# State-space layer of a two-block network: B, C and step units read ahead of x, with turns and B-by-C products between units

**Profile.** One profiled execution on the slowest core, in us unless ns is written; L12 is line 12 of the kernel. 1 busy time (PEld: TensorE's weight loads), 2 busy tenths in 40 slices (PEclk: granted clock), 3 DMA queues, 4 the chain that ended last, 5 costly groups with the idle time before them and its releaser, 6 DMA issues.

```text
span 3060.1 us, 61776 instructions
## 1 busy us (share of the span) xinstructions
PE 2890.5 (94%) x24756; PEld 2772.1 (91%) x24756; DVE 2267.7 (74%) x3614; ACT 1404.9 (46%) x2279; POOL 398.1 (13%) x430
## 2 busy tenths in 40 slices
PE   5999999999999999999999999699989899999898
PEld 5999887899999988779999999599978899999898
DVE  7999565578878775556787888589867688777654
ACT  3446533444444563444444445544677344444342
POOL 0025001010200210200102012001026201102002
PEclk9999999999999999999999999799989899999899
DMA  9995302459968641125787885189522388676353
GB/s 342 350 373 158 124 9 97 131 191 326 335 232 283 214 152 64 54 72 186 255 319 263 312 324 170 58 309 327 186 82 72 132 302 322 235 261 212 111 186 131
DMA packets 172725, 632.19 MB, mean 207 GB/s; under 512 B 19169, under 2 KB 19553, under 8 KB 172001
## 3 DMA queue, kind: packets, MB, share of 16 engines
q1 hardware_dynamic: 123696, 450.79, 42.0%
q10 hardware_dynamic: 48816, 178.41, 16.9%
HBM read 628.07 MB, written 1.05 MB: 206 GB/s over the span
## 4 chain that ended last, share of the span: by engine, by line
PE 84%; DVE 11%; ACT 3%; issue 1%; DMA 1%; POOL 0%; DVEq 0%; ACTq 0%; POOLq 0%
PE psum L581 23%; PE psum L583 23%; PE psum L582 23%; DVE w_lo L549 3%; DVE xl L2151 2%; PE psum L599 1%; DVE ada_w L628 1%; PE psum L600 1%; DVE bc L2151 1%; PE psum L605 1%; PE psum L2299 1%; PE psum L1495 1%; PE psum L1498 1%; PE psum L2328 1%; PE psum L2219 1%
## 5 line engine op out<-in xcount | busy, mean ns | idle before, releaser
L581 PE MATMUL psum<-h_hi,w_hi 128*128 128x256 f32 x4464 | 1257.4, 282 | 1.2 <-ACT qn L1940 0.9
L582 PE MATMUL psum<-h_hi,w_lo 128*128 128x256 f32 x4464 | 1250.6, 280 | 0.0
L583 PE MATMUL psum<-h_lo,w_hi 128*128 128x256 f32 x4464 | 1249.0, 280 | 0.0
L549 DVE TENSOR_TENSOR w_lo<-raw,w_hi 128x1024 fp32r<-128x1024 f32 x852 | 1065.7, 1253 | 193.0 <-ACT w_hi L536 192.0
L536 ACT ACTIVATE w_hi<-raw 128x1024 fp32r<-128x1024 f32 x852 | 875.1, 1055 | 386.8 <-DMA raw<-stream_dram 229.4
L581 PEld LDWEIGHTS psum<-h_hi,w_hi 128*128 128x128 f32 x4464 | 843.1, 189 | 8.4 <-issue 5.3
L582 PEld LDWEIGHTS psum<-h_hi,w_lo 128*128 128x128 f32 x4464 | 843.3, 189 | 0.5
L583 PEld LDWEIGHTS psum<-h_lo,w_hi 128*128 128x128 f32 x4464 | 843.0, 189 | 0.0
L581 PE MATMUL psum<-u_hi,w_hi 128*128 128x256 f32 x1584 | 442.8, 280 | 0.0
L582 PE MATMUL psum<-u_hi,w_lo 128*128 128x256 f32 x1584 | 442.1, 279 | 0.0
L583 PE MATMUL psum<-u_lo,w_hi 128*128 128x256 f32 x1584 | 442.0, 279 | 0.0
(11 more groups left out here) (385 smaller groups left out, 3411.0 us busy)
## 6 DMA issues: line engine op xcount, KB each, us to landing
raw<-stream_dram SPq DMA_DIRECT2D x852, 512.0 KB, 4.2
ada_w<-ada_dram ACTq DMA_DIRECT2D x328, 512.0 KB, 4.7
tmp<-c_dram ACTq DMA_DIRECT2D x8, 512.0 KB, 3.7
x<-x_dram SPq DMA_DIRECT2D x1, 1024.0 KB, 9.9
ctx_x<-ctx_dram ACTq DMA_DIRECT2D x1, 1024.0 KB, 4.8
means<-means_dram ACTq DMA_DIRECT2D x1, 1024.0 KB, 4.8
out_dram<-tmp SPq DMA_DIRECT2D x1, 1024.0 KB, 3.9
const<-const_dram SPq DMA_DIRECT2D x1, 753.0 KB, 13.2
```

Of the source, the lines that this page charges most:

```text
L549: p.nc.vector.tensor_tensor(p.w_lo[:, slot].rearrange("p k m -> p (k m)"), p.raw[:, slot], p.w_hi[:, slot].rearrange("p k m -> p (k m)").b ...
L581: mm(out, p.w_hi[:, slot, k], hi, start=start, stop=False, skip_group_check=skip)
L582: mm(out, p.w_lo[:, slot, k], hi, start=False, stop=False, skip_group_check=skip)
L583: return mm(out, p.w_hi[:, slot, k], lo, start=False, stop=stop, skip_group_check=skip)
```

**Timings so far.**

| of the kernel before | value |
|---|---|
| median of 3 executions | 3063.94 us |
| the profiled execution | 3061.89 us |
| its span | 3060.1 us |
| TensorE busy | 2890.5 us (94%) |
| VectorE busy | 2267.7 us (74%) |
| ScalarE busy | 1404.9 us (46%) |
| GpSimd busy | 398.1 us (13%) |
| mean granted TensorE clock | 0.971 of full speed |
| chain that ended last, shares | PE 84%, DVE 11%, ACT 3% |

**Computes.**

```
xbc = silu(conv5(u @ w_in[:, 2048:5120]))       # x: 16 tiles of 128 channels, B: 4 tiles, C: 4 tiles
dt  = softplus(u @ w_in[:, 5120:5184] + dt_bias) # 32 heads x 2 directions; a running sum gives the decays
# context: B and x alone
state[h] = B.T @ (x * (dt * decay to the end))
# tokens
y[h] = (B.C of the pairs of tokens * exp(differences of decay)) @ x + C * exp(decay) @ state[h] + d * x
out  = (rmsnorm(y * silu(u @ w_in[:, :2048])) @ w_out)   # z: 16 tiles
```

**Change tried.** The stream of the two projections is ordered B, C, step, x (over the context B, step, x). The step rows are computed in the middle of the projection, tiles are turned two at a time between units, and over the tokens the columns and B by C are made there too. The stage `state` is gone: the states are made by groups of 8 heads and direction, two groups between units and two after the last one, with the weighting of x on GpSimd for seven of the eight parts and on VectorE for the last. GpSimd also does the squares of the next norm ahead of these. Over the tokens, z units 0 and 1 run before the loop of `mix`, and the later z units stand at q = 3, 5, ... 29; in the loop `out` goes ahead of `gate`, and the tanh and gate of z unit t stand at step q = 2t + 2, as before. Rows rotate through the same four PSUM banks, shifted by two. The diff, cut to its core:

```diff
-    return [by_tile(np.concatenate([xbc, dt], 1))]
+    xs, bc = xbc[:, : N_X * P], xbc[:, N_X * P :]
+    return [by_tile(np.concatenate([bc, dt, xs], 1))]
...
-        self.sconv_in = self.over("sconv_in", 32768, [P, 4, 264])
+        self.sconv_ctx = self.over("sconv_ctx", 32768, [P, 4, 264])
+        self.sconv_x = self.over("sconv_x", 65536, [P, 4, 264])
...
-        self.xw = self.over("xw", 0, [P, 2, 2048])
+        self.xw = self.over("xw", 65536, [P, 2, 2, 512])
...
+SSD_BANKS = (5, 4, 7, 6)
+
+
+def turned_at(st, u):
+
+    if st.on_ctx and u in (6, 8):
+        return (u - 6) // 2
+    i = u - st.n_dt - 5
+    return 2 * st.on_ctx + i // 2 if i >= 0 and i % 2 == 0 and i // 2 < 6 else None
+
+
+def turned_pair(st, j):
+
+    if st.on_ctx:
+        return (N_X + 2 * j, N_X + 2 * j + 1) if j < 2 else (2 * j - 4, 2 * j - 3)
+    return 2 * j, 2 * j + 1
+
+
+def conv_tile(st, k):
+    return N_X + k if k < st.n_dt else k - st.n_dt
+
+
...
+    a, u0, mm, ident, n_bc = st.at, st.unit0, p.nc.tensor.matmul, p.c("ident"), st.n_dt
+    last = 7 + 2 * st.on_ctx
+
+    def turn(j):
+        s0, s1 = turned_pair(st, j)
+        pe.wait_ge(p.sem["act_done"], a("act_done") + (s1 - N_X + 1 if s1 >= N_X else s1 + n_bc + 1))
+        if j >= 2:
+            pe.wait_ge(p.sem["sturn_out"], a("sturn_out") + j - 1)
+        for n in range(4):
+            src = p.sxbc((s0, s1)[n // 2])[:, n % 2 * P : n % 2 * P + P]
+            ins = p.nc.tensor.transpose(p.psum[:, j % 2, n * P : n * P + P], src, ident)
+        ins.then_inc(p.sem["sturned"], 1)
+
+    def columns_of(rows):
+        pe.wait_ge(p.sem["dt_ready"], a("dt_ready") + 1)
+        for c in range(2):
+            ins = mm(p.psum[:, 3, c * ROWS : c * ROWS + ROWS], rows[0:ROWS, c * P : c * P + P], ident[0:ROWS, 0:ROWS],
+                     start=True, stop=True)
+        ins.then_inc(p.sem["cols_done"], 1)
+
+    def b_by_c(g):
+        pe.wait_ge(p.sem["act_done"], a("act_done") + N_BC + g + 1)
+        if g == 1:
+            pe.wait_ge(p.sem["cols_ready"], a("cols_ready") + 1)
+        if g >= 2:
+            pe.wait_ge(p.sem["cb_out"], a("cb_out") + g - 1)
+        for s in range(2):
+            for n in range(2):
+                at = (2 * s + n) * P
+                ins = mm(p.psum[:, 2 + g % 2, at : at + P], p.sxbc(N_X + g)[:, s * P : s * P + P],
+                         p.sxbc(N_X + N_BC + g)[:, (1 - n) * P : (1 - n) * P + P], start=True, stop=True)
+        ins.then_inc(p.sem["cb_done"], 1)
+
+    def state(g):
+        for d in range(2):
+            pe.wait_ge(p.sem["xw_ready"], a("xw_ready") + 2 * (2 * g + d) + 2)
+            if g:
+                pe.wait_ge(p.sem["state_out"], a("state_out") + 2 * g + d - 1)
+            for c in range(2):
+                ins = mm(p.psum[:, 2 + d], p.b_tok[:, c, g * P : g * P + P], p.xw[:, d, c], start=c == 0, stop=c == 1)
+            ins.then_inc(p.sem["state_sum"], 1)
+
...
+    first_pair(p, pe, st, [p.psum[:, SSD_BANKS[u], 0:T] for u in range(2)])
+    for u in range(2, st.n_conv + 1):
+        if u >= 4:
+            pe.wait_ge(p.sem["proj_out"], a("proj_out") + u - 3)
+        pe.wait_ge(p.sem["lo_ready"], u0 + u + 1)
         for k in range(UNIT):
+            ins = three_pass(p, p.psum[:, SSD_BANKS[u % 4], 0:T], (u0 + u) % SLOTS, k, p.h_hi[:, k], p.h_lo[:, k],
+                             k == 0, k == UNIT - 1)
         ins.then_inc(p.sem["unit_done"], 1)
+        if turned_at(st, u) is not None:
+            turn(turned_at(st, u))
+        if u == n_bc + 5:
+            columns_of(p.rows if st.on_ctx else p.soft)
+        if not st.on_ctx and u >= 12 and u % 2 == 0 and u < 20:
+            b_by_c((u - 12) // 2)
+        if st.on_ctx and u in (15, 19):
+            state((u - 15) // 4)
+    if st.on_ctx:
+        turn(last - 1)
+        turn(last)
+        state(2)
+        state(3)
+        pe.wait_ge(p.sem["state_out"], a("state_out") + 8)
     else:
+        pe.wait_ge(p.sem["proj_out"], a("proj_out") + st.n_conv - 1)
+        z_unit(p, pe, st.mix, 0)
+        turn(last - 1)
+        z_unit(p, pe, st.mix, 1)
+        turn(last)
 
 
...
+    for u in range(st.n_conv + 1):
+        k = u if u < n_bc else u - 1
+        if u > 1:
+            split_hi(p, act, u0 + AHEAD + u)
+        act.wait_ge(p.sem["unit_done"], u0 + u + 1)
+        raw = p.psum[:, SSD_BANKS[u % 4], 0:T]
+        if u == n_bc:
+            f(p.rows[0:ROWS], raw[0:ROWS], ACT.Copy).then_inc(p.sem["proj_out"], 1)
+        else:
+            if k >= 4:
+                act.wait_ge(p.sem["conv_done"], a("conv_done") + k - 3)
+            t = conv_tile(st, k)
+            f(p.sxbc(t), raw, ACT.Identity, scale=w[:, t, 2:3], bias=bias[:, t : t + 1])
+            f(raw_in[:, k % 4, 2 : 2 + T], raw, ACT.Copy).then_inc(p.sem["proj_out"], 1)
+            if k >= 2:
+                silu(k - 2)
+        if u == n_bc + 1:
+            gate_steps(p, act, st)
+        if turned_at(st, u - 1) is not None:
+            turned(turned_at(st, u - 1))
+        if not st.on_ctx and u == n_bc + 3:
+            act.wait_ge(p.sem["dt_step"], a("dt_step") + 7)
+            f(p.row_parts[0:ROWS], p.rows[0:ROWS], ACT.Copy).then_inc(p.sem["gate_fn"], 1)
+        if not st.on_ctx and u > 12 and u % 2 and u < 21:
+            b_by_c((u - 13) // 2)
+        if st.on_ctx and u in (16, 20):
+            state((u - 16) // 4)
+    silu(st.n_conv - 2)
+    silu(st.n_conv - 1)
+    if turned_at(st, st.n_conv) is not None:
+        turned(turned_at(st, st.n_conv))
+    for j in range(2):
+        turned(6 + 2 * st.on_ctx + j)
+    if st.on_ctx:
+        state(2)
+        state(3)
+
+
+def gate_steps(p, act, st):
+    a, f, fn, e = st.at, p.nc.scalar.activation, st.at("gate_fn"), p.var[0:ROWS]
+    act.wait_ge(p.sem["proj_out"], a("proj_out") + st.n_dt + 1)
     f(p.exp_a[0:ROWS], st.par(p, "a_log")[0:ROWS], ACT.Exp).then_inc(p.sem["gate_fn"], 1)
     f(e, p.rows[0:ROWS], ACT.Abs, bias=st.par(p, "dt_bias")[0:ROWS]).then_inc(p.sem["gate_fn"], 1)
     act.wait_ge(p.sem["gate_fn"], fn + 2)
     else:
         act.wait_ge(p.sem["dt_step"], a("dt_step") + 3)
...
+    if st.on_ctx:
+        norm_gpsimd(p, pool, st.next_norm)
+        pool.wait_ge(p.sem["cols_ready"], a("cols_ready") + 1)
+        for i in range(7):
+            weighted_x(p, pool, p.nc.gpsimd, st, i // 2, i % 2)
+
+
+def weighted_x(p, eng, engine, st, g, d):
+
+    a = st.at
+    eng.wait_ge(p.sem["sturn_out"], a("sturn_out") + 2 * g + 4)
+    if g:
+        eng.wait_ge(p.sem["state_sum"], a("state_sum") + 2 * g + d - 1)
+    heads, part = slice(d * SH + 8 * g, d * SH + 8 * g + 8), slice(g * 512, g * 512 + 512)
+    for c in range(2):
+        engine.tensor_tensor(
+            p.xw[:, d, c].rearrange("p (h n) -> p h n", h=8), p.x_tok[:, c, part].rearrange("p (h n) -> p h n", h=8),
+            p.scols[:, 0, c, heads].unsqueeze(2).broadcast_to([P, 8, 64]), ALU.mult,
+        ).then_inc(p.sem["xw_ready"], 1)
 
 
...
+    for k in range(st.n_conv):
+        u = k if k < n_bc else k + 1
+        if k == n_bc:
+            split_lo(p, dve, u0 + AHEAD + n_bc)
+        if u > 1:
+            split_lo(p, dve, u0 + AHEAD + u)
+        dve.wait_ge(p.sem["proj_out"], a("proj_out") + u + 1)
+        t = conv_tile(st, k)
+        out, src = p.sxbc(t), raw_in[:, k % 4]
         for i, j in enumerate((0, 1, 3, 4)):
             if i:
+                dve.wait_ge(p.sem["conv_step"], a("conv_step") + 3 * k + i)
             v.scalar_tensor_tensor(out, src[:, j : j + T], w[:, t, j : j + 1], out, ALU.mult, ALU.add).then_inc(
                 p.sem["conv_step" if i < 3 else "conv_done"], 1)
+        if k == n_bc:
+            step_rows(p, dve, st)
+        if k == n_bc + 3 and not st.on_ctx:
+            dve.wait_ge(p.sem["gate_fn"], a("gate_fn") + 6)
+            v.tensor_tensor(
+                p.row_parts[ROWS : 2 * ROWS], p.rows[0:ROWS], p.row_parts[0:ROWS].bitcast(F32), ALU.subtract
+            ).then_inc(p.sem["dt_ready"], 1)
+        if k == n_bc + 5:
+            dve.wait_ge(p.sem["cols_done"], a("cols_done") + 1)
+            v.tensor_copy(p.scols[:, 0].rearrange("p c r -> p (c r)"), p.psum[:, 3, 0 : 2 * ROWS]).then_inc(
+                p.sem["cols_ready"], 1)
+    if st.on_ctx:
+        dve.wait_ge(p.sem["cols_ready"], a("cols_ready") + 1)
+        dve.wait_ge(p.sem["xw_ready"], a("xw_ready") + 14)
+        weighted_x(p, dve, v, st, 3, 1)
+
+
+def step_rows(p, dve, st):
...
+def z_unit(p, pe, st, t):
+    u0 = st.unit0
+    if t >= 2:
+        pe.wait_ge(p.sem["sz_made"], st.at("sz_made") + t - 1)
+    pe.wait_ge(p.sem["lo_ready"], u0 + t + 1)
+    for k in range(UNIT):
+        ins = three_pass(p, p.psum[:, Z_BANKS[t % 2], 0:T], (u0 + t) % SLOTS, k, p.h_hi[:, k], p.h_lo[:, k],
+                         k == 0, k == UNIT - 1)
+    ins.then_inc(p.sem["unit_done"], 1)
+
...
-                z_unit(q // 2)
+            if q == 0:
+                pe.wait_ge(p.sem["sturn_out"], a("sturn_out"))
```

(184 more changed lines are left out.)

5 lines of the change are left out of this document (removed).

**Estimate beforehand.** It took a serial chain to bound the context's tail, VectorE the tokens' projection, and a serial cycle of 8.7 us the loop of mix. The sum -14 + 2 + 18 = +6 us gave 3070 us, between 3052 and 3089.

**Outcome.** The edit cost 0.6% of the run time.

The changed kernel takes 3085.13 us (median of 7 executions, 3079.98 to 3091.51), the kernel before 3067.13 us (median of 7, 3062.34 to 3073.48): a ratio of 1.006, 95% interval 1.0045 to 1.0075. It is slower by 18 us.

A forecast was written before the change was run, and what follows sets the result against it.

The forecast's parts named there:

- the context -14 us: Context, last unit to next norm: of 43.0 us about 21 stay, the loop becomes about 8 us longer; 14 us saved.
- the projection over the tokens +2 us: Tokens' projection, set by VectorE, 66.8 us busy of 73.0: mix's loop starts 2 us later, though with two z units done.
- the mixing loop +18 us: Loop of mix: twelve cycles, each 1.6 us more than 7.07 us, add 20 us; 2 come back, 18 us lost.
- the serial cycle in the loop: Loop of mix: z unit t+1 waits for gate t-1, made one step before, behind that step's exponentials; 8.7 us a cycle.
- the tail behind the last unit: Context, after the last unit: about 21 us expected to stay, two groups of states, weighted on GpSimd.
- the projection 8 us longer: Context's projection loop, with step rows on VectorE and turns and sums on TensorE: about 8 us longer.
- the wait of TensorE at the second B-by-C product: Tokens' projection: TensorE waits at B by C of group 1 for columns VectorE copies after the next convolution, about 4 us.
- The second term: Tokens' projection: the step rows enter VectorE's chain, about 7 us.
- the 2 us that the forecast gave back: Loop of mix: z units taken out of the loop give back 2 of the 20 us added by twelve cycles.
- The strongest way to the other side: Loop of mix: z wait hidden by ScalarE and VectorE running ahead, loop keeps 7.07 us, kernel near 3050 us; faster had 0.23.

**Why the prediction was right.**

I forecast 3070 us, slower by 6 us, in a range of 3052 to 3089, with slower as the likeliest way. Measured were 3085 us, slower by 18 us. The forecast added three terms: the context -14 us, the projection over the tokens +2 us, the mixing loop +18 us. The traces show -16.1, +0.3 and +34.0. The direction of each loss and gain and the serial cycle in the loop were right; the loop's size was half of what it turned out to be, and the clock's part in it stood at nothing. That 3085 us still lies in the range is owed to a range 37 us wide.

**The main cause.** The kernel got slower because the change put each z unit of the mixing loop one pair of steps earlier, where it needs a PSUM bank that VectorE's gate frees only at the end of the step just before. TensorE, ScalarE and VectorE, which overlapped before, then ran one after the other: a pair of steps took 9.1 to 10.7 us (10.0 in the mean of twelve) instead of 7.07 us. With the z units put back by one pair and nothing else altered, the pair took 7.07 us again and the kernel 3048.75 us instead of 3085.13; with this placement (and the gate behind the output step) put alone into the kernel before, it took 3110.9 us instead of 3063.9. Against this loss stands the gain over the context, 16.1 us in the trace.

**The context, forecast -14 us.** Right: the trace shows -16.1 us, and the context's part alone made the kernel 15.3 us faster. The two pieces were both off and cancelled. The forecast had the tail behind the last unit at 21 us; from the end of the last convolution to the next norm it took 12.5 us. GpSimd's last two multiplies by weights took 2.04 us there and VectorE's two 1.29; the forecast gave its 21 us no parts, so which of them was too high stays open. It had the projection 8 us longer; it became 13 us longer (first eviction to the end of the last convolution, 64.0 us before, 77.2 after). In the middle the step rows keep VectorE from its next split for 4.1 us (1886.36 to 1890.51), and the convolution steps and splits beside GpSimd's multiplies take 7.1 us more than their like without them.

**The projection over the tokens, forecast +2 us with two z units done.** Right: 101.9 us against 101.6. Of its terms, the wait of TensorE at the second B-by-C product for the columns was forecast at 4 us; the view of waits has 4.8:

```profile
PE psum L2115 <- DVE scols L2303: 4.8, 1, 4.8
```

The second term was 7 us for the step rows in VectorE's chain. In the chain that ended last they take 7.6 us, from ScalarE's table load for the exponential at 2185.04 to VectorE's next split at 2192.65. But VectorE was still at a convolution until 2188.3, so its own work was held up for only 4.4 us: this term was too large for the place it was put.

**The loop, forecast +18 us: the term that was mis-sized.** It came to +34 us. The cycle (z unit, products, rows, exponentials, multiply, output step, gate) was named as it stands in the trace, but at 8.7 us where the full-clock cycle takes 9.1 to 9.2. Its parts were off both ways. The forecast counted two items of exponentials, 1.9 us, and one multiply by B-by-C, 0.6 us. In the chain it is the other way round: the exponentials of one item, 1.06 us, and then both multiplies, 0.93 and 0.96 us. The price of a multiply was read from the first one of the loop, 0.57 us; further on, in the kernel before too, two of them take 1.96 us:

```profile
2330.83 1.96 DVE L2441 TENSOR_TENSOR sw<-sw,cbt 128x384 f32<-128x384 f32 x2 [1.46 <-ACT sw L2379]
```

The z unit takes 3.1 us from the gate to the products and not 2.8; output step, gate and signals take 1.3 and not 1.6. Twelve cycles at 2.1 us over 7.07 are 25 us, where the forecast had 20.

The second thing is the clock, for which the forecast had no term. TensorE waited for the gate ahead of each of the twelve z units, mostly for 1.8 us, and seven of these units ran some 15 of their 24 matmuls at 0.21 us instead of 0.117. That is 1.55 us more each, 11 us in all. The sum is 36 us; less the 2 us that the forecast gave back for z units taken out of the loop, which no run measured by itself, it is the 34 us of the trace.

With the gate ahead of the output step the wait fell to 0.95 us and the cycle to 8.28 us. In the profiled execution the clock stayed at 1.00, and the median of ten was 3059.6 us, 25.5 us less. The tokens' stages of its trace are 21 us shorter: about 11 us of that are twelve cycles of 0.9 us, and about as much the slow z units that are gone. The 4.5 us between 21 and 25.5 are not accounted for. So 11 us on the chain brought twice as much. That the shorter wait is what kept the clock up fits both traces; it was not changed by itself.

**The strongest way to the other side**, that ScalarE and VectorE run far enough ahead to hide the wait, needed their work of the next step not to depend on TensorE's rows behind the z unit. It does depend: ScalarE is idle for 3.5 to 3.9 us ahead of such a step where the z unit ran at full clock, and for 5.4 us where it did not. What I had priced for that case, 3050 us, is what the kernel takes once the wait is taken out: 3048.75 us.

**What to carry to other kernels.**

Moving a producer earlier in one engine's program is only free if what it waits for is also earlier: count, for each wait of the moved instruction, how many steps lie between it and its releaser, and what the releaser itself needs of the same engine behind the moved instruction. A distance that shrinks from three steps to one can close a cycle over all engines, though no engine has more to do. Price such a cycle with durations from the middle of the loop, where the engines run at once, and leave room for a lower clock if it makes TensorE wait again and again: here that was 11 of 36 us.

**What the runs showed of the hardware.**

- **VectorE is slower while GpSimd multiplies.** The timelines of the changed kernel, when GpSimd begins to weight x over the context:

```profile
1907.61 2.04 DVE L2292 SCALAR_TENSOR_TENSOR xl<-sconv_ctx,par,xl 128x256 f32<-128x256 f32 x4
1909.57 1.22 DVE L555 TENSOR_TENSOR w_lo<-raw,w_hi 128x1024 fp32r<-128x1024 f32 x1
1910.71 4.04 DVE L2292 SCALAR_TENSOR_TENSOR xl<-sconv_ctx,par,xl 128x256 f32<-128x256 f32 x4
1914.67 2.06 DVE L555 TENSOR_TENSOR w_lo<-raw,w_hi 128x1024 fp32r<-128x1024 f32 x1
```

```profile
1911.05 4.60 POOL L2269 TENSOR_TENSOR xw<-x_tok,scols 128x512 f32<-128x512 f32 x4 [33.25 <-ACT x_tok L2177]
```

  Four steps of the convolution take 4.04 us instead of 2.04 and a split of weights 2.06 instead of 1.22, while GpSimd makes four multiplies of 1.15 us; in the chain the slowed steps follow each other every 1.15 to 1.19 us, one for each of GpSimd's. The Trainium skill, SBUF — State Buffer, section "SBUF: two separate sides", says that VectorE's instructions with two SBUF inputs and GpSimd's that read SBUF take a shared pair of ports in turn, each for its whole length. The pace of the two engines in this trace agrees.
- **GpSimd's price.** Its multiplies of 128x512 took 1.04 us at least, 1.22 us in the median of 14 and 2.02 us at most. The Trainium skill, GPSIMD Engine Reference, section "3.1 Elementwise — side-by-side cycle accounting", has 4497 ns for 2048 elements of a two-input operation; an estimate from that page is 1.12 us for 512, and the fastest and the median of the trace lie on either side of it.
- **The clock fell with waits of 1.8 us.** Such a wait once in a cycle of 9 to 11 us went with a granted clock of 0.90 in the loop, in the changed kernel and in the kernel before with early z units alike, and the matmuls of seven of twelve and eight of fourteen z units were at the lower level (1.2 GHz) for most of their length. Waits of 0.95 us in cycles of 8.28 us went with 1.00 in the one execution traced. What exactly decides between them these runs don't show.
- **Scatter.** The 1850 us of code ahead of the change took between 1847.0 and 1856.5 us in the six profiled executions; a difference of 5 us between two single executions says nothing without the stages.
